# Sums of squares added on VectorE, twenty slots for the experts' weights, and hidden values turned back in 128x128 products

## What was changed

Three things change. First, for four norms (1, 3, 4 and 7) VectorE adds the squares of tiles 0 to 6 into a part of `rstd`, and TensorE does two products by ones, one of that sum and one of tile 7, instead of eight. Second, the experts' ring has 20 slots: the two new ones are a tile of 16 KB per partition that also holds `chunk_reset`, they are the first in order, and their units are issued ahead of the loads of the RWKV output weights. The scratch of dynamic DMA is set to 2048. Third, a light group's hidden values are turned back by seven products of 128x128, each of which takes a tile from both halves, instead of 28 of 64x64; tile order, the pairing of tiles in a down unit (`DOWN_TILES`) and the down units' source address go with it, and one unit in seven is fetched in 4 KB instead of 8 KB pieces.

```diff
-UNIT_SLOT, UNIT_RING = 2 * D, 18
+UNIT_SLOT, UNIT_RING = 2 * D, 20
+LT_SIDE_TILES = LT_TILES // 2
+DOWN_TILES = [(0, 1), (2, 3), (7, 8), (9, 10), (4, 5), (11, 12), (6, 13)]
...
-        chunk_reset = sb("chunk_reset", TOK)
+        spare = sb("spare_reset", 2 * UNIT_SLOT)
+        chunk_reset = spare[:, 2 * UNIT_SLOT - TOK:2 * UNIT_SLOT]
...
-            places = [at(off, UNIT_SLOT) for off in (0, 17664, 19712, 25856, 27904)]
+            places = [spare[:, UNIT_SLOT * i:UNIT_SLOT * i + UNIT_SLOT] for i in range(2)]
+            places += [at(off, UNIT_SLOT) for off in (0, 17664, 19712, 25856, 27904)]
...
-        AFTER_GATE, AFTER_W_O, AFTER_TURN, AFTER_RES = 7, 8, 14, 16
+        BEFORE_W_O, AFTER_GATE, AFTER_W_O, AFTER_TURN, AFTER_RES = 2, 9, 10, 16, 18
...
+        def fold_sum(n, width):
+
+            return rstd[:, SEG:SEG + width] if n == 4 else rstd[:, 0:width]
...
             for cid, src in enumerate(chunks):
+                if cid == first["rw_o"]:
+                    sp.wait_ge(S["sums"], 4 * SC)
+                    for u in range(BEFORE_W_O):
+                        sp.dma_start(unit_view("gate", u, u), gu[0, P * u:P * u + P, 0:LT_COLS]).then_inc(unit_in[u], 16)
...
-                    rows = wd[e, LT_COLS * (u // 7):LT_COLS * (u // 7) + LT_COLS, :]
-                    sp.dma_start(unit_slots[i], rows.rearrange("(p v k) n -> p v (k n)", p=P, k=2)[:, u % 7, :]).then_inc(unit_in[i], 16)
+                    rows = wd[e, LT_COLS * (u // 7):LT_COLS * (u // 7) + LT_COLS, :].rearrange("(s p c) n -> p s c n", s=2, p=P)
+                    tiles = DOWN_TILES[u % 7]
+                    (s, c), whole = divmod(tiles[0], LT_SIDE_TILES), tiles[1] == tiles[0] + 1
+                    src = rows[:, s, c:c + 2, :].rearrange("p c n -> p (c n)") if whole else rows[:, :, c, :]
+                    dst = unit_slots[i] if whole else unit_view(kind, u, i)
+                    sp.dma_start(dst, src).then_inc(unit_in[i], 16)
...
+            def stat_folded(n, width, bank=7):
+
+                pe.wait_ge(S["sq_used"], KT * n - 1)
+                T.matmul(ps[bank][:, 0:width], ones[:, :], fold_sum(n, width), start=True, stop=False)
+                pe.wait_ge(S["sq_ready"], KT * n)
+                T.matmul(ps[bank][:, 0:width], ones[:, :], sq[:, TOK:TOK + width],
+                         start=False, stop=True).then_inc(S["sq_used"], 1)
...
-            project(first["gla_o"], Y1, TOK, 4, lambda n: stat(1, n - 2, TOK) if n >= 2 else None,
-                    lambda k: pe.wait_ge(S["fn_done"], k + 1))
-            stat(1, 6, TOK)
-            stat(1, 7, TOK)
+            project(first["gla_o"], Y1, TOK, 4, None, lambda k: pe.wait_ge(S["fn_done"], k + 1))
+            stat_folded(1, TOK)
...
-                        if half and i in (1, 3):
-                            stat(3 + i // 2, j, SEG, 0)
+                        if half and (i, j) in ((1, 4), (3, KT - 1)):
+                            stat_folded(3 + i // 2, SEG, 0)
...
-                    if 2 * i + j >= 2:
-                        stat(7, 2 * i + j - 2, SEG)
...
-            stat(7, 6, SEG)
-            stat(7, 7, SEG)
+            stat_folded(7, SEG)
...
-                by_tile = LT_HID.rearrange("p (m j) -> p j m", j=LT_TILES)
-                for j in range(LT_TILES):
-                    for h in range(2):
-                        rows = slots_at(h, CH)
-                        ins = T.matmul(ps[2 + j // 7][rows, CH * (j % 7):CH * (j % 7) + CH], by_tile[rows, j, :],
-                                       ident[rows, rows], start=True, stop=True, skip_group_check=True)
-                    if j % 7 == 6:
+                by_tile = LT_HID.rearrange("p (m c) -> p c m", c=LT_SIDE_TILES)
+                for c in range(LT_SIDE_TILES):
+                    ins = T.matmul(ps[2 + c // 4][:, P * (c % 4):P * (c % 4) + P], by_tile[:, c, :], ident[:, :],
+                                   start=True, stop=True, skip_group_check=True)
+                    if c in (3, LT_SIDE_TILES - 1):
                         ins.then_inc(S["hid_t"], 1)
...
+            def fold(n, k, width):
+
+                dve.wait_ge(S["sq_ready"], KT * (n - 1) + k + 1)
+                total = fold_sum(n, width)
+                if k > 1:
+                    dve.wait_ge(S["sq_used"], KT * (n - 1) + k)
+                Vv.tensor_tensor(total, total if k > 1 else sq[:, 0:width], sq[:, (k % 2) * TOK:(k % 2) * TOK + width],
+                                 ALU.add).then_inc(S["sq_used"], 1 if k > 1 else 2)
...
+                    if sg == 0 and k >= 2:
+                        fold(4, k - 1, SEG)
...
+            for k in range(1, KT - 1):
+                fold(1, k, TOK)
             post(1, O1, TOK, 0, 0, (0, 1))
...
+            for k in range(1, KT - 1):
+                fold(3, k, SEG)
             post_half(0)
...
+            for k in range(1, KT - 1):
+                fold(7, k, SEG)
             post(7, O3, SEG, 1, 0, (1,))
...
-                        t0 = LT_TILES * g + 7 * b
-                        Vv.tensor_copy(LT_HX[:, t0:t0 + 7, :], ps[2 + b][:, 0:LT_BANK].rearrange("p (a b) -> p a b", a=7)).then_inc(S["hh"], 1)
+                        n_c = (4, 3)[b]
+                        dst = LT_HX[:, LT_TILES * g:LT_TILES * g + LT_TILES, :].rearrange("p (s c) t -> p c s t", s=2)
+                        Vv.tensor_copy(dst[:, 4 * b:4 * b + n_c], ps[2 + b][:, 0:P * n_c].rearrange("p (c s t) -> p c s t", c=n_c, s=2)).then_inc(S["hh"], 1)
...
-    nc = bacc.Bacc("TRN2", target_bir_lowering=False, num_devices=1)
+    nc = bacc.Bacc("TRN2", target_bir_lowering=False, num_devices=1, dynamic_dma_scratch_size=2048)
```

More of the change, by code:

```diff
@@ L277, in hybrid_backbone @@
         GW2A, GW2B = at(4096, D), at(5120, D)
-        HEAD_SUM = chunk_reset[:, 0:HP * 2 * HP].rearrange("p (a b) -> p a b", a=HP)
+        HEAD_SUM = chunk_reset[:, TOK - HP * 2 * HP:TOK].rearrange("p (a b) -> p a b", a=HP)
         HEAD_SPREAD = at(6144, HP, P)
@@ L533, in hybrid_backbone @@
         assert len(unit_slots) == UNIT_RING
-        in_ring = {place: (first["rw_o"] + c) % RING for place, c in ((5, 4), (6, 5), (8, 0), (9, 1), (10, 2), (11, 3))}
+        in_ring = {place: (first["rw_o"] + c) % RING for place, c in ((7, 4), (8, 5), (10, 0), (11, 1), (12, 2), (13, 3))}
         unit_in = [w_in[in_ring[i]] if i in in_ring else sem(f"unit_in{i}") for i in range(UNIT_RING)]
@@ L583, in _ @@
                     row += rows
+            gu, wd = A["moe_w_gu"][0], A["moe_w_d"][0]
             for cid, src in enumerate(chunks):
+                if cid == first["rw_o"]:
+                    sp.wait_ge(S["sums"], 4 * SC)
+                    for u in range(BEFORE_W_O):
+                        sp.dma_start(unit_view("gate", u, u), gu[0, P * u:P * u + P, 0:LT_COLS]).then_inc(unit_in[u], 16)
                 if cid >= RING:
@@ L599, in _ @@
                         sp.dma_start(W2[16 * d:16 * d + 16, d, :], A["gla_w_g2"][0, d]).then_inc(S["small_in"], 16)
-            gu, wd = A["moe_w_gu"][0], A["moe_w_d"][0]
             def fetch_light(e, n, kind, u):
@@ L642, in _ @@
                 for place, (kind, u) in enumerate(LT_NEED if n in LIGHT else NEED):
+                    if UNITS * n + place < BEFORE_W_O:
+                        continue
                     if UNITS * n + place < UNIT_RING:
@@ L1415, in light_down @@
                     pe.wait_ge(unit_in[i], unit_landed(n, "down", 7 * g + v, True))
-                    pe.wait_ge(S["hh"], evictions_before(n, g) + 1 + (v >= 3))
+                    pe.wait_ge(S["hh"], evictions_before(n, g) + 1 + (v >= 4))
                     w = unit_view("down", 7 * g + v, i)
@@ L1419, in light_down @@
                         for h in range(2):
-                            ins = T.matmul(ps[6 + h][slots_at(h, CH), :], LT_HX[:, LT_TILES * g + 2 * v + k, :], w[:, k, 512 * h:512 * h + 512],
+                            ins = T.matmul(ps[6 + h][slots_at(h, CH), :], LT_HX[:, LT_TILES * g + DOWN_TILES[v][k], :], w[:, k, 512 * h:512 * h + 512],
                                            start=(g + v + k == 0), stop=(g == LT_GROUPS - 1 and v == 6 and k == 1))
```

## The computation

```python
def rmsnorm(x, g):
    xf = x.astype(jnp.float32)
    y = xf * lax.rsqrt(jnp.mean(xf * xf, axis=-1, keepdims=True) + NORM_EPS)
    return (y * g.astype(jnp.float32)).astype(x.dtype)

def swiglu(h, w_gu, w_d):
    a, b = jnp.split(h @ w_gu, 2, axis=-1)
    return (jax.nn.silu(a) * b) @ w_d

def moe_ffn(h, router, w_gu, w_d):
    logits = (h @ router).astype(jnp.float32)
    top_logits, top_idx = lax.top_k(logits, TOP_K)
    weights = jax.nn.softmax(top_logits, axis=-1)
    combine = jnp.sum(jax.nn.one_hot(top_idx, N_EXPERTS, dtype=jnp.float32) * weights[..., None], axis=-2)
    out = jnp.zeros(h.shape, jnp.float32)
    for e in range(N_EXPERTS):
        out = out + combine[..., e:e + 1] * swiglu(h, w_gu[e], w_d[e])
    return out.astype(h.dtype)

# in each layer, for the latent and (in layer 0) the context tokens:
    x_lat = x_lat + m_lat[2] * rmsnorm(y_lat, norm_g[i, 1])
    x_lat = x_lat + m_lat[5] * rmsnorm(ffn(modulate(x_lat, norm_g[i, 2], m_lat[3], m_lat[4])), norm_g[i, 3])
```

## The kernel as it stood

| | before |
|---|---|
| median of the runs | 2339.78 us |
| the profiled execution | 2337.49 us, its span 2335.7 us |
| TensorE products | 2212.0 us busy, 95% of the span, 20331 instructions |
| VectorE | 732.5 us, 31% |
| ScalarE | 478.9 us, 21% |
| DMA | 502.79 MB, mean 215 GB/s |
| mean granted clock of TensorE | 0.985 |

### Profiler output for the unedited kernel

How to read it: one execution, slowest core, us unless ns; L and a number is a source line. 1 busy time by engine, 2 the same in 40 slices (tenths; PEclk the granted TensorE clock), 3 DMA queues, 4 the chain that set the end, 5 groups by cost and what they waited for, 6 DMA issues and landing times.

```text
span 2335.7 us, 45435 instructions
## 1 busy us (share of the span) xinstructions
PE 2212.0 (95%) x20331; PEld 1533.3 (66%) x20332; DVE 732.5 (31%) x1292; ACT 478.9 (21%) x859; POOL 55.5 (2%) x165
## 2 busy tenths in 40 slices
PE   7999889999999999888998899999999999999995
PEld 4474664688888877788877887543776443875442
DVE  1032560633330126777376763300000010000001
ACT  3134111311110117453423432200000000000001
POOL 0000000600000000000000000000000000000000
PEclk9999999999999999999999999999999999999998
DMA  8254202532224471102440026799999999999995
GB/s 294 72 201 157 75 1 86 170 106 90 90 90 140 149 252 55 37 4 74 129 172 3 4 74 234 306 419 420 410 406 376 415 419 419 405 409 369 420 420 238
DMA packets 146635, 502.79 MB, mean 215 GB/s; under 512 B 9570, under 2 KB 73380, under 8 KB 129540
## 3 DMA queue, kind: packets, MB, share of 16 engines
q1 hardware_dynamic: 144820, 494.27, 54.8%
q0 software_dynamic: 1616, 5.54, 0.8%
HBM read 498.72 MB, written 1.05 MB: 214 GB/s over the span
## 4 chain that ended last, share of the span: by engine, by line
PE 44%; DVE 4%; DMA 3%; SPq 3%; issue 1%; ACT 1%; DVEq 0%; ACTq 0%
PE banks L1393 10%; PE banks L1166 8%; PE banks L1493 7%; PE banks L1475 4%; PE banks L1420 3%; DMA ring_arena<-in_moe_w_d 3%; PE banks L890 3%; SPq L607 2%; SPq L610 1%; PE banks L1456 1%; PE banks L1406 1%; PE banks L1321 1%; PE banks L1377 1%; DVE ring_arena L2323 1%; PE banks L1113 1%
## 5 line engine op out<-in xcount | busy, mean ns | idle before, releaser
L890 PE MATMUL banks<-ring_arena 128*128 128x256 f32 (+1 forms) x1024 | 312.2, 463 | 5.6 <-ACT ring_arena L1579 4.5
L890 PEld LDWEIGHTS banks<-ring_arena 128*128 128x128 f32 x1024 | 193.3, 191 | 123.4 <-issue 96.0
L1393 PE MATMUL banks<-ring_arena 128*64 128x448 f32 x1288 | 251.5, 542 | 8.5 <-DMA ring_arena<-in_moe_w_gu 8.5
L1030 PE MATMUL banks<-ring_arena 128*128 128x256 f32 x1056 | 235.2, 382 | 3.8 <-ACT ring_arena L1550 2.4
L1166 PE MATMUL banks<-ring_arena 64*64 64x128 f32 (+1 forms) x6080 | 202.3, 258 | 28.6 <-DVE ring_arena L2328 12.8
L1030 PEld LDWEIGHTS banks<-ring_arena 128*128 128x128 f32 x1056 | 200.6, 191 | 34.0 <-ACT ring_arena L1550 3.9
L1166 PEld LDWEIGHTS banks<-ring_arena 64*64 64x64 f32 x6080 | 189.6, 136 | 36.1 <-issue 19.2
L1393 PEld LDWEIGHTS banks<-ring_arena 128*64 128x64 f32 x1288 | 89.6, 137 | 162.8 <-issue 140.4
L1083 PE MATMUL banks<-ring_arena 128*128 128x256 f32 x704 | 157.4, 380 | 0.6 <-issue 0.6
L1083 PEld LDWEIGHTS banks<-ring_arena 128*128 128x128 f32 x704 | 133.0, 190 | 25.4 <-issue 7.6
L1493 PEld LDWEIGHTS banks<-ring_arena 128*64 128x64 f32 x2912 | 139.8, 137 | 6.3 <-issue 6.1
(11 more groups left out here) (373 smaller groups left out, 2393.8 us busy)
## 6 DMA issues: line engine op xcount, KB each, us to landing
ring_arena<-in_moe_w_gu SPq DMA_DIRECT2D x213, 896.0 KB, 18.0
ring_arena<-in_moe_w_d SPq DMA_DIRECT2D x95, 1024.0 KB, 19.3
ring_arena<-in_mod_w SPq DMA_DIRECT2D x48, 1024.0 KB, 6.8
x_stream<-in_moe_w_gu SPq DMA_DIRECT2D x30, 896.0 KB, 18.2
ring_arena<-in_ff_w_gu SPq DMA_DIRECT2D x22, 1024.0 KB, 5.2
ring_arena<-in_ff_w_d SPq DMA_DIRECT2D x22, 1024.0 KB, 4.9
ring_arena<-in_rw_w_rkv SPq DMA_DIRECT2D x20, 1024.0 KB, 5.2
ring_arena<-in_gla_w_in SPq DMA_DIRECT2D x12, 1024.0 KB, 5.6
```

The source lines that it names most:

```text
L890: ins = T.matmul(b[:, 0:width], w[:, k, j * P:j * P + P], src[:, k, :], start=(k == 0), stop=(k == KT - 1))
L1030: ins = T.matmul(ff_bank(bank, q), lhs[:, k, :], rhs[:, k, :], start=(fresh and k == 0), stop=(k == 3), skip_group_check=True)
L1393: ins = T.matmul(ps[bank + b][slots_at(h, CH), 0:LT_BANK], XG[:, k, 0:CH], w[:, col:col + LT_BANK], start=(k == 0), stop=(k == KT - 1), sk ...
```

## A guess before measuring

TensorE sets the pace in projections and dense feed-forward, the weight stream sets the experts' end. Sums 10, early lead 4 and slumps 10 make 24 us of 2339.8, so 2315 us, 8 times in 10 between 2304 and 2328.

## Timing with the edit

New time over old: 0.9867, so faster.

The kernel takes 2309.76 us (median of six runs, 2303.58 to 2317.31) against 2339.85 us before on the same chip: ratio 0.9867, 95% interval 0.9832 to 0.9902, so 31 us faster by the ratio, with 23 to 39 us inside the interval. The forecast was 2315 us.

The account below looks back on a forecast made before the run.

Parts of the forecast that it names:

- Sums by products: Ahead of the experts: 24 products by ones leave a busy TensorE, most of 11.4 us on the path, taken as 10 us.
- 24 of the 128 products: Products by ones removed ahead of the experts: 18 of 256 columns, 6.8 us, and six of 512, 4.6 us.
- That the folds would not make TensorE wait: Ahead of the experts: folds go to an idle VectorE; last fold and last square come about when they came before.
- Room in the ring: Experts' weight stream: two more ring slots give 4 us of lead at the start and 10 us after the wide experts.
- two units fetched during the scan: Ahead of the experts: 1.8 MB less to fetch afterwards, 4.4 us at 419 GB/s, counted as 4 in the sum.
- the slumps of the stream after the two wide experts: Stream at 375 and 359 GB/s against 419, 5.2 and 7.2 us lost; two slots win back 10 of 12 us.
- the ring full ahead of the experts: Ahead of the experts the ring is full and the queues idle, 0.28 busy at 1460 to 1480 us.
- The turning: Light experts: a group's 56 records, 3.6 us, become 14 or so, some 2 us saved in each of 12 groups.
- That a faster turn is hidden by the stream: Light experts: the turn's saving is mostly hidden, adding nothing to the end beyond the lost transfers already counted.
- What the forecast held against itself: Strongest way to the other side: folds and 4 KB pieces eat the slots' gain, about 2345 us; no separate chance given.
- folds that delay the late sum: Post-norm, part of the case for about 2345 us: interleaved folds make the single late sum of squares wait.
- 4 KB pieces that slow the stream: Experts' down units, part of the case for about 2345 us: 4 KB pieces slow a saturated stream.

## Review

### Why the prediction was right in the sum and wrong in three of its steps

The main cause of the 31 us (ratio 0.9867) is two things of about equal size: the products by ones that left a busy TensorE, and two more slots for a stream of expert weights that sets the end. With the folds alone the kernel ran at a ratio of 0.9935, 15 us; with 18 slots and all else changed at 0.9932; with all 20 slots at 0.9867, 15 us more, and the two intervals of these (0.9906 to 0.9957, 0.9832 to 0.9902) do not overlap. Worked out from the traces the first is 12.9 us and the second 13.1. Their sum of 26 us, the forecast 24 (which from 2339.8 give 2315.8, not 2315) and the measured 31 all lie inside the interval of 23 to 39 us, so the whole time cannot tell them apart; the terms are judged by the traces.

**Sums by products, forecast at 10 us of a possible 11.4: the term was too small.** Twenty-four products of 64 went. The forecast took "24 of the 128 products" at 0.379 us for 256 columns and an estimate of 0.76 us for 512, a record's duration each. The 128 are records, two to a float32 product, and what a product costs is the distance to the next one: 0.43 us for 256 columns (790.80 to 791.23 us) and 0.86 us for 512 (355.07 to 355.93 us). Eighteen and six of them are 12.9 us. Of these 5.1 and 5.2 us were seen to go from the attention output projection and the dense down stage; the last 2.6 us, in the RWKV output projection, show only where the clock was the same (below). The Trainium skill, page "Perfetto Trace Analysis", section "Tensor Engine Instruction (MATMUL, LD_WEIGHTS)", says of TensorE's records that their end is estimated by the profiler; here the pair of records bears 0.59 us and the next product starts after 0.43, so start-to-start is the figure to use. That the folds would not make TensorE wait held: no idle time stands before a folded sum in the dense down stage, and the single wait in the attention projection is the 0.49 us for the last square that was there before.

**Room in the ring, forecast at 14 us: the sizes held, one of the reasons did not.** The forecast gave 4.4 us (taken as 4) to "two units fetched during the scan" and 10 to the slumps of the stream after the two wide experts. From the experts' first product to the last landing the time fell from 832.7 to 819.6 us, 13.1 us. The bytes give the split: 408 GB/s over the 832.7 us and 412 over the 819.6 are some 339.7 and 337.7 MB, the 1.8 MB of two units less, or 4.4 us, and in the two slumps, at 409 and 410 GB/s instead of 393 and 388, the stream lost 3.8 and 5.3 us less, 9.1 us. What failed is the reason for the 4.4: it was not the early fetch. With 20 slots and nothing fetched during the scan the stretch took 820.5 us, only 0.9 us more, since the queues moved nothing from 1450 to 1460 us even then. The lead is the number of slots already given up: 17 units had landed there, where with 18 slots it is 15. That the amount came out right is luck, as two slots and two early units are the same 1.8 MB. The forecast also had the ring full ahead of the experts; its last three slots were given up only some 3 us ahead of their first product. With two of these held back until the first units were used, the stretch took 826.3 us, 6.7 us more: 4.9 of them in the first 20 us, and 1.4 in the slumps, to which the stream then came with less lead.

**The turning, forecast to fall from 3.6 to about 1.6 us a group: this step failed.** It fell to 3.44 us. Seven products of 128x128 were left of 28 of 64x64, but the columns that TensorE has to load one after the other stayed as many. Either way that is 1792 columns, and at 3.60 and 3.44 us an estimate of 2.0 and 1.9 ns a column. The stationary operand takes every fourteenth column before (56 bytes apart) and every seventh after (28 bytes). A kernel whose seven products load 128 neighbouring columns, and which gets the hidden values in an order that the down weights do not have, took 1.76 us a turn, 1.0 ns a column, and its weight load 0.192 us a record instead of 0.327. The Trainium skill, page "SBUF — State Buffer", section "Door 1: The DMA port swizzle (why `[64,N]` ≈ `[32,N]`)", says that SBUF has 16-byte lines, and that at least two hits in a line are needed for full bandwidth; by that rule steps of 56 and 28 bytes are slow and one of 4 bytes is not, and the three runs agree.

**That a faster turn is hidden by the stream: this held, by a run of its own.** The turn at 1.76 us, 20 us of TensorE less over 12 groups, gave a ratio of 0.9861 (0.9827 to 0.9895) against 0.9867, where 20 us on the path would have given 0.978. In its trace TensorE's weight loads waited 30.9 us for down weights instead of 6.2.

**What the forecast held against itself**, folds that delay the late sum and 4 KB pieces that slow the stream, did not occur: the stream ran at 419 GB/s in the light experts before and after, and with the folds and the new down layout the experts took 834.2 us with 18 slots against 833.3 us without that layout.

The two profiles differ by 22.5 us: 2.8 up to the experts' first product, where 12.9 went by the count of products, 13.1 in the experts, and 6.6 at the end. The 6.6 are likely no effect of the change. The end after the last landing was 26.1 us in the profile before and 18.8 to 19.5 us in all others. One of these is of the kernel before with only the DMA scratch made smaller, which ran at a ratio of 1.0002 (0.9979 to 1.0025). A gain of 6.6 us would be 0.9972, just outside that interval, so the scratch is an unlikely cause; no second profile without it is there to show it. Ahead of the experts the clock fell at other moments. In the unchanged first 340 us TensorE lost 4.4 us, in part at least to a granted clock of 0.66 from 290 to 300 us where it had been 1.00 (before, then after):

```profile
290.00:300.00 10.00, 7.20 (x60) 6.27 (x57) 7.09 (x13) 2.22 (x4) 0.00 (x0) 1.00 0.00 0
```

```profile
290.00:300.00 10.00, 7.84 (x44) 7.01 (x43) 8.10 (x13) 2.22 (x4) 0.00 (x0) 0.66 0.00 0
```

The RWKV output projection lost six products of 0.43 us, and yet took 37.1 us (1407.5 to 1444.6) instead of 35.6 (1411.6 to 1447.2), at a granted clock of 0.50 from 1406 to 1418 us where before it was 0.80, 0.50 and 0.85 in these three stretches of 4 us. The same work took 36.9, 35.7, 36.9, 33.0 and 37.1 us in the other five profiles with the folds. In the one of 33.0 us, that of the turning with neighbouring columns, the clock was back at 1.00 as early as before the change, and there the 2.6 us show. Why the clock came back later in the others is not shown.

### What to carry to other kernels

Price an instruction that leaves a busy TensorE by the distance from its start to the next start, and count float32 products, not records. Where fewer, larger products replace many small ones, count the stationary columns that are loaded one after the other, and look at their step: here the number stayed at 1792, and at a step of 28 bytes the turn took 3.44 us against 1.76 at 4 bytes. Where a stream of weights sets the end and an earlier stage leaves the queues idle, every slot given up so far being filled, a slot is worth its own transfer at the start and again after each stretch in which the engine, not the stream, sets the pace; fetching the same units earlier was worth next to nothing (0.9 us).

### What the runs showed of the hardware

- A load of 128 float32 columns as stationary operand took 0.192 us with neighbouring columns and 0.327 us with every seventh; a load of 64 columns with every fourteenth took 0.218 us. (These are the records' durations; the starts of the records lie closer together.)
- The same program's clock falls at other moments from one execution to the next, and six runs of one kernel spread over 14 us (2303.58 to 2317.31). A trace shows a stage's change to a tenth of a microsecond only where both clocks are the same: one projection with the same work took 33.0 to 37.1 us in six traces, at granted clocks of 0.50 for longer or shorter in its first 10 us.
- The end of the program, after the last landing, took 26.1 us in the one profile before the change and 18.8 to 19.5 us in seven others; the sync engine's queue waited 6.7 us for TensorE's sequencer there, and 1.7 us in the kernel before with the small DMA scratch. Whether the execution or the scratch makes the difference is open.
